# Forget logits as extra columns of the value projection in a hybrid attention layer

**Trace summary.** The page is one execution under the profiler, slowest core; times in us unless marked ns, Lnnn a source line. Parts: engine busy times, 40 slices in busy tenths (PEclk is TensorE's granted clock), DMA queues, the critical chain, the costliest instruction groups (busy, mean ns, idle before and its releaser), DMA issues.

```text
span 460.7 us, 7670 instructions; the slowest of 8 cores (458.8 to 460.7 us)
## 1 busy us (share of the span) xinstructions
PE 452.1 (98%) x2998; PEld 400.9 (87%) x2998; DVE 275.4 (60%) x497; ACT 245.6 (53%) x416; POOL 24.3 (5%) x31
## 2 busy tenths in 40 slices
PE   6999999999999999999999999999999999999996
PEld 6888768888888897999888888998999999999994
DVE  2591425697977996534276565773333667666765
ACT  4790445689888957532263735464043544454463
POOL 1000000220201430000000000000000000000000
PEclk9899999999999999999999999999999999999999
DMA  7873003070202122022025161655999999999981
GB/s 213 269 256 123 2 0 93 3 248 26 92 1 91 46 89 97 1 91 92 1 97 177 64 211 46 189 206 146 309 315 332 294 322 310 322 322 308 325 287 46
DMA packets 21763, 74.45 MB, mean 162 GB/s; under 512 B 2352, under 2 KB 3776, under 8 KB 21728
## 3 DMA queue, kind: packets, MB, share of 16 engines
q1 hardware_dynamic: 19360, 68.91, 46.0%
q10 hardware_dynamic: 2368, 5.06, 3.4%
HBM read 73.40 MB, written 0.56 MB: 161 GB/s over the span
## 4 chain that ended last, share of the span: by engine, by line
PE 87%; DVE 7%; DMA 3%; ACT 2%; issue 1%; SPq 0%; DVEq 0%; ACTq 0%
PE project L424 16%; PE scores L424 15%; PE project L461 6%; PE project L462 6%; PE project L463 6%; PE turn_and_values L844 5%; PE project L429 3%; PE project L431 3%; PE project L430 3%; PE turn_and_values L549 3%; PE scores L535 3%; PE scores L429 2%; PE scores L431 2%; PE scores L430 2%; DVE prob L1355 2%; PE turn_and_values L567 2%
## 5 line engine op out<-in xcount | busy, mean ns | idle before, releaser
L461 PE MATMUL project<-x_split,ring_h 128*128 128x512 f32 x112 | 45.8, 409 | 0.0
L463 PE MATMUL project<-x_split,ring_l 128*128 128x512 f32 x112 | 44.0, 393 | 0.0
L462 PE MATMUL project<-x_split,ring_h 128*128 128x512 f32 x112 | 44.0, 392 | 0.0
L424 PEld LDWEIGHTS project<-own_x_scaled,raw 128*128 128x128 f32 x336 | 39.4, 190 | 3.0 <-DVE prob L1446 1.7
L424 PE MATMUL project<-own_x_scaled,raw 128*128 128x130 f32 x336 | 40.9, 276 | 0.1
L424 PEld LDWEIGHTS scores<-token_scale,raw 128*128 128x128 f32 x336 | 39.2, 190 | 0.7
L424 PE MATMUL scores<-token_scale,raw 128*128 128x130 f32 x336 | 39.7, 274 | 0.0
L1238 ACT ACTIVATE prob<-stage,cols 128x128 f32<-128x128 f32 x44 | 19.3, 486 | 29.3 <-DVE stage L1648 29.3
L429 PE MATMUL project<-ring_h,x_split 128*128 128x256 f32 (+1 forms) x112 | 33.2, 296 | 0.0
L431 PE MATMUL project<-ring_h,x_split 128*128 128x256 f32 (+1 forms) x112 | 32.9, 294 | 0.0
L430 PE MATMUL project<-ring_l,x_split 128*128 128x256 f32 (+1 forms) x112 | 32.9, 294 | 0.0
(11 more groups left out here) (255 smaller groups left out, 1028.4 us busy)
## 6 DMA issues: line engine op xcount, KB each, us to landing
raw<-in_wall SPq DMA_DIRECT2D x105, 512.0 KB, 6.0
attn_out<-in_wall SPq DMA_DIRECT2D x9, 512.0 KB, 6.5
raw<-in_xt SPq DMA_DIRECT2D x8, 512.0 KB, 6.8
cum<-in_wall SPq DMA_DIRECT2D x8, 512.0 KB, 6.0
raw<-neg_cum_forget ACTq DMA_DIRECT2D x4, 512.0 KB, 5.0
cum<-neg_cum_forget ACTq DMA_DIRECT2D x4, 512.0 KB, 5.5
prob<-in_xt ACTq DMA_DIRECT2D x1, 520.0 KB, 4.0
out<-attn_out ACTq DMA_DIRECT2D x1, 256.0 KB, 2.1
```

Of the source, the lines that this page charges most:

```text
L424: mm = pe.matmul(o[:, 0:T], raw[RAW[i]][:, kt * P:(kt + 1) * P], moving[:, kt, :], start=kt == first, stop=kt == last)
L461: pe.matmul(pjb[c], hi[:, kt, :], xh, start=kt == 0, stop=False)
L462: pe.matmul(pjb[c], hi[:, kt, :], xl, start=False, stop=False)
L463: mm = pe.matmul(pjb[c], lo[:, kt, :], xh, start=False, stop=kt == KT - 1)
```

**Starting point.**

- time, median of 3 runs: 463.23 us (463.12 to 463.92)
- time of the profiled execution: 462.49 us
- its span on the slowest core: 460.7 us
- TensorE busy: 452.1 us, 98%
- VectorE busy: 275.4 us, 60%
- ScalarE busy: 245.6 us, 53%
- GpSimd busy: 24.3 us, 5%
- mean granted clock of the slowest core: 0.996
- chain that ended last: TensorE 87%, VectorE 7%, DMA 3%, ScalarE 2%
- broadcast of a row of the bias, 512 KB, issue to landing: 5.5 us (buffer `cum`), 5.0 us (buffer `raw`)
- weight tile, 512 KB, issue to landing: 6.0 us

**Reference program.**

```
h = rms_norm(x, g_mix); proj = h @ w_in                       # D = 1024, S = 1024
q_sb, k_sb, v_sb, q_fx, k_fx, v_fx = slices of proj           # 8 heads of 64 each
q_fx, k_fx = rms_norm(q_fx, g_q), rms_norm(k_fx, g_k)
log_f = log_sigmoid(proj[..., OFF_FORGET:OFF_GATE] + b_forget)   # 8 columns, one for each head
gates = sigmoid(proj[..., OFF_GATE:] + b_gate)

y_sb: z = q k^T / 8; w = exp(log_sigmoid(z) + sum of log_sigmoid(-z) over later keys), strictly causal; w v
y_fx: c = cumsum(log_f); z = q k^T / 8 + c[t] - c[s]; softmax over s <= t; softmax v

x = x + (gates_A * (y_sb @ w_o_sb) + gates_B * (y_fx @ w_o_fx)) @ w_out
h = rms_norm(x, g_ffn); u = causal_conv3(h @ w_up)
x = x + (silu(u_gate) * u_value) @ w_down                     # D_FF = 2816
```

**Modification.** The 8 forget columns of the input projection are appended to the first four heads' value weights of the forgetting heads: the two weight tiles concerned become 128x(4x264) in the ring, their first 256 columns of each group from the weight tile, the last 8 from the constants. `v_fx` for n = 0 to 7 makes 264 columns, and VectorE takes the last 8 out of the bank with scale and bias. After n = 7 the logarithm of the sigmoid is computed with tokens on partitions, for all 8 tiles of 128 tokens at once (128x64). Three shifted additions give, for every tile, the sum of the tiles before it. Two matmuls, one by a triangle of ones and one by all ones, give the running sum with 64 rows (tile, head) of 128 tokens. ScalarE stores it and loads the first two heads' rows; the bias and weights of the first forgetting pair stand later among the value tiles. The early forget matmuls, their chains and the scan are gone.

```diff
+FORGET_W = [WIDX["v", FX, 0], WIDX["v", FX, 1]]
+FORGET_RINGS = [slot_of(w)[1] for w in FORGET_W]
...
-        wf = pt_t[:, 0:5 * KT * H].rearrange("p (k r h) -> p k r h", k=KT, r=5)
...
-        wf_full = cols[:, C_WF:C_WF + KT * H].rearrange("p (k h) -> p k h", k=KT).unsqueeze(2).broadcast_to([P, KT, 4, H])
...
+        ring_wide = [W + 4 * H * (j in FORGET_RINGS) for j in range(RING)]
+        ring_h = [sb(f"ring_h{j}", [P, ring_wide[j]], F32R) for j in range(RING)]
+        ring_l = [sb(f"ring_l{j}", [P, ring_wide[j]], F32R) for j in range(RING)]
...
+        f_at = [4 * T]
+        for n in (TB * H, TB * H, H + TB * H, 2 * H + TB * H, 4 * H + TB * H, P):
+            f_at.append(f_at[-1] + n)
+        f_z, f_ln, f_log, f_sum1, f_sum2, f_pad = (o_t[:, f_at[n]:f_at[n + 1]] for n in range(6))
+        f_cum, f_pad = o_t[0:TB * H, 4 * T:4 * T + P], f_pad[0:TB * H, :]
+        tri = prob_buf[2][:, 0:P]
...
+        def forget_parts(w):
+
+            j = slot_of(w)[1]
+            return (t[j][:].rearrange("p (k n) -> p k n", k=4) for t in (ring_h, ring_l))
+
+        def forget_weights(w):
+
+            i = FORGET_W.index(w)
+            return cols[:, C_WF + 4 * H * i:C_WF + 4 * H * (i + 1)].rearrange("p (k h) -> p k h", k=4)
...
-                if i == ITEM_OF_W[WIDX["k", 2]]:
-
-                    sp.wait_ge(f_dve, 3)
-                    sp.dma_start(cum_dram[:, :], cum[0:H, :]).then_inc(cum_stored, 16)
...
+                    if w in FORGET_W:
+                        hi, lo = forget_parts(w)
+                        pool.tensor_tensor(lo[:, :, 2 * P:], forget_weights(w), hi[:, :, 2 * P:].bitcast(F32), ALU.subtract)
+                        hi, lo = hi[:, :, 0:2 * P], lo[:, :, 0:2 * P]
+                        pool.tensor_tensor(lo, raw[RAW[i]].rearrange("p (k n) -> p k n", k=4), hi.bitcast(F32), ALU.subtract).then_inc(low_g, 1)
+                    else:
+                        pool.tensor_tensor(lo, raw[RAW[i]], hi.bitcast(F32), ALU.subtract).then_inc(low_g, 1)
...
-            def forget(o, c):
-
-
-                for kt in range(KT):
-                    for part in range(2):
-                        mm = pe.matmul(o[0:5 * H, :], wf[:, kt, :, :], xhl[:, kt, part, HALF * c:HALF * c + HALF],
-                                       start=kt == 0 and part == 0, stop=kt == KT - 1 and part == 1)
-                mm.then_inc(forget_done, 1)
...
-                    hi, lo = (a.rearrange("p (k n) -> p k n", k=4)[:, kt % 4, :] for a in parts(w + kt // 4))
-                    mm = v_step(v_fx_bank(n)[:, 0:2 * P], t, kt, hi, lo, kt == 0, kt == KT - 1)
+                    wide = forget_parts(w + kt // 4) if hh == 0 else (a.rearrange("p (k n) -> p k n", k=4) for a in parts(w + kt // 4))
+                    hi, lo = (a[:, kt % 4, :] for a in wide)
+                    mm = v_step(v_fx_bank(n)[:, 0:2 * P + H * (hh == 0)], t, kt, hi, lo, kt == 0, kt == KT - 1)
...
+            def forget_turn():
+
+                pe.wait_ge(f_tri, 1)
+                pe.wait_ge(f_dve, 4)
+                pe.wait_ge(hq_dve, 1)
+                pe.matmul(pv[0:TB * H, 0:P], f_log[:, H:], tri, start=True, stop=False)
+                pe.matmul(pv[0:TB * H, 0:P], f_sum1[:, H:H + TB * H], ones[:], start=False, stop=True).then_inc(f_turned, 1)
...
-            pe.wait_ge(wf_low, 1)
-            pe.wait_ge(col_ln, 1)
-            forget(pv, 0)
...
             for c in range(2):
                 mm = pe.matmul(sc[0][:, HALF * c:HALF * c + HALF], ones[:], prob_buf[2][:, HALF * c:HALF * c + HALF], start=True, stop=True)
             mm.then_inc(row_summed, 1)
-            forget(pjb[1], 1)
...
-                    pe.wait_ge(f_summed, 2)
...
             for n in range(TB, 2 * TB):
                 v_fx(n)
+                if n == TB:
+                    forget_turn()
...
-                        act.activation(parts(w)[0], t, ACT.Copy).then_inc(w_high, 1)
+                        if w in FORGET_W:
+                            hi = list(forget_parts(w))[0]
+                            act.activation(hi[:, :, 2 * P:], forget_weights(w), ACT.Copy)
+                            act.activation(hi[:, :, 0:2 * P], t.rearrange("p (k n) -> p k n", k=4), ACT.Copy).then_inc(w_high, 1)
+                        else:
+                            act.activation(parts(w)[0], t, ACT.Copy).then_inc(w_high, 1)
...
-            act.activation(wf[:, :, 0:4, :], wf_full, ACT.Copy).then_inc(wf_high, 1)
...
-            for c in range(2):
-                act.wait_ge(forget_done, c + 1)
-                act.activation(prob_buf[2][0:H, HALF * c:HALF * c + HALF], (pv, pjb[1])[c][4 * H:5 * H, :], ACT.Copy).then_inc(f_crossed, 1)
-
-            act.wait_ge(f_scaled, 2)
-            act.activation(prob_buf[2][0:H, :], prob_buf[2][0:H, :], ACT.Identity, bias=cols[0:H, C_BF:C_BF + 1]).then_inc(f_act, 1)
-            act.wait_ge(f_act, 1)
-            act.activation(cum[0:H, :], prob_buf[2][0:H, :], ACT.Abs).then_inc(f_act, 1)
-            act.wait_ge(f_act, 2)
-            act.activation(cum[0:H, :], cum[0:H, :], ACT.Exp, scale=-1.0).then_inc(f_act, 1)
             q_out(0)
-            act.wait_ge(f_act, 3)
-            act.activation(cum[0:H, :], cum[0:H, :], ACT.Ln, bias=1.0).then_inc(f_act, 1)
...
-            load_cum(0)
-            load_cum(1)
...
-                if n in (10, 13):
-                    fx_weights(heads_of(PAIRS)[n // 13])
+                if n == TB:
+                    act.wait_ge(f_logit, TB)
+                    act.activation(f_ln, f_z, ACT.Abs).then_inc(f_act, 1)
+                    act.wait_ge(f_act, 1)
+                    act.activation(f_ln, f_ln, ACT.Exp, scale=-1.0).then_inc(f_act, 1)
+                    act.wait_ge(f_act, 2)
+                    act.activation(f_ln, f_ln, ACT.Ln, bias=1.0).then_inc(f_act, 1)
+                if n == TB + 1:
+                    act.wait_ge(cum_done, 1)
+                    act.dma_start(cum_dram.rearrange("h (t s) -> t h s", s=P), f_cum).then_inc(cum_stored, 16)
+                if n == TB + 2:
+                    load_cum(0)
+                    load_cum(1)
+                if n in (13, 14):
+                    fx_weights(heads_of(PAIRS)[n - 13])
                 v_out(FX, n)
...
+                if br == FX and hh == 0:
+                    dve.scalar_tensor_tensor(out=f_z[:, t * H:t * H + H], in0=v_fx_bank(n)[:, 2 * P:2 * P + H], scalar=rcol[:, t:t + 1],
+                                             in1=cols[:, C_BF:C_BF + H], op0=ALU.mult, op1=ALU.add).then_inc(f_logit, 1)
...
-                else:
-                    dve.wait_ge(cum_stored, 16)
...
+            def forget_sums():
+
+                n = TB * H
+                dve.wait_ge(f_act, 3)
+                dve.wait_ge(f_pads, 1)
+                dve.wait_ge(f_logit, TB)
+                dve.scalar_tensor_tensor(out=f_log[:, H:], in0=f_z, scalar=0.0, in1=f_ln, op0=ALU.min, op1=ALU.subtract).then_inc(f_dve, 1)
+                dve.wait_ge(f_dve, 1)
+                dve.tensor_tensor(f_sum1[:, 2 * H:], f_log[:, H:], f_log[:, 0:n], ALU.add).then_inc(f_dve, 1)
+                dve.wait_ge(f_dve, 2)
+                dve.tensor_tensor(f_sum2[:, 4 * H:], f_sum1[:, 2 * H:], f_sum1[:, 0:n], ALU.add).then_inc(f_dve, 1)
+                dve.wait_ge(f_dve, 3)
+                dve.tensor_tensor(f_sum1[:, 2 * H:], f_sum2[:, 4 * H:], f_sum2[:, 0:n], ALU.add).then_inc(f_dve, 1)
 
...
-            for c in range(2):
-                dve.wait_ge(f_crossed, c + 1)
-                logits = prob_buf[2][0:H, HALF * c:HALF * c + HALF]
-                dve.tensor_tensor(logits, (pv, pjb[1])[c][0:H, :], logits, ALU.add).then_inc(f_summed, 1)
-                dve.wait_ge(f_summed, c + 1)
-                dve.tensor_tensor(logits, logits, rms[0:H, HALF * c:HALF * c + HALF], ALU.mult).then_inc(f_scaled, 1)
...
-            dve.wait_ge(f_act, 2)
-            dve.tensor_scalar(prob_buf[2][0:H, :], prob_buf[2][0:H, :], 0.0, None, ALU.min).then_inc(f_dve, 1)
...
-            dve.wait_ge(f_act, 4)
-            dve.wait_ge(f_dve, 1)
-            dve.tensor_tensor_scan(cum[0:H, :], cum[0:H, :], prob_buf[2][0:H, :], 0.0, ALU.add, ALU.subtract).then_inc(f_dve, 1)
-            dve.wait_ge(f_dve, 2)
-            dve.wait_ge(pad_sem, 16)
-            dve.tensor_tensor(cum[0:H, :], cum[0:H, :], o_t[0:H, 0:S], ALU.add).then_inc(f_dve, 1)
...
+                if n == 6:
+                    dve.wait_ge(hq_picked, 1)
+                    dve.tensor_scalar(tri, maskr[:, 0, :].bitcast(F32), 0.0, None, ALU.is_lt).then_inc(f_tri, 1)
+                if n == TB:
+                    forget_sums()
+                if n == TB + 1:
+                    dve.wait_ge(f_turned, 1)
+                    dve.wait_ge(pad_sem, 16)
+                    dve.tensor_tensor(f_cum, f_pad, pv[0:TB * H, 0:P], ALU.subtract).then_inc(cum_done, 1)
+                if n in (12, 13):
+                    fx_bias((a, b)[n - 12])
+                if n in (14, 15):
+                    fx_weights((a, b)[n - 14])
```

(47 more changed lines are left out.)

**Estimate beforehand.** The prediction took TensorE to bound the kernel wherever the change acts: 463.2 - 7.5 (forget matmuls removed) + 0.7 (eight more columns) + 0.4 (turning matmuls) = 456.8 us, range 455.3 to 458.8.

**After the run.** Faster: a run takes 1.1% less time than it did.

| | before | after |
|---|---|---|
| time, median of 6 runs each, measured together | 464.05 us | 459.17 us (458.24 to 461.17) |
| ratio of the times | | 0.9888, 95% interval 0.9866 to 0.9910 |
| time of the profiled execution, its span | 462.49, 460.7 us | 458.25, 456.4 us |
| TensorE busy | 452.1 us | 447.7 us |
| VectorE, ScalarE, GpSimd busy | 275.4, 245.6, 24.3 us | 271.0, 241.1, 23.8 us |

What follows compares the result with a forecast made beforehand.

Steps and rivals of the forecast that it cites:

- TensorE's queue alone counts: From 160 us on TensorE is almost always busy; only its queue's changes sum, ScalarE and VectorE count if opening a wait.
- Removed: 7.5 us: Two runs of 16 forget matmuls, from 52.17 and 62.78 us, leave TensorE's queue: 3.7 and 4.1 us, less 0.3 change-over.
- The new chain hides: Logarithms and sums run under scores and value tile 8; the bias is back by 209 us, needed near 210.5.
- Added: 1.1 us: TensorE's added work: 192 value matmuls of 264 instead of 256 columns, 0.7 us, and two turning matmuls, about 0.4 us.
- eight columns at the slope between two lengths: Value matmuls: from 0.232 us at 512 columns and 0.113 at 256, eight more cost 3.7 ns each, 0.7 us in all.
- 0.4 us for two matmuls: The two turning matmuls, which make the running sum, add about 0.4 us to TensorE's queue.

**Why the prediction was right about the gain and wrong about its size.**

**What the change does to the time.** It takes 32 matmuls of 512 columns out of the queue of the engine that never waits, and that is 7.5 us. It puts 3.1 us back further on, half of it through two small fp32 matmuls. The kernel came out 5.2 us faster by the ratio (0.9888, 0.9866 to 0.9910) and 4.9 by the medians, and 6.4 was forecast. The forecast read 456.8 us off a kernel at 463.2; measured together, the kernel before took 464.05 and the changed one 459.17, just above the forecast range of 455.3 to 458.8. So 0.8 us of the 2.4 us by which it missed is the level of those runs, and 1.5 us is the size of the change. The two parts read from the traces give 4.4 us, at the low end of the interval: the sum was 2 us too good, and the runs came out some 0.5 to 0.8 us better than these parts, which no part of the change accounts for. In the profiled executions the 0.8 us lies in an earlier start of the column sums, ahead of the change, where the cores differ by up to 2.4 us among themselves.

**"TensorE's queue alone counts": right in the main.** It was busy 452.1 of 460.7 us before and 447.7 of 456.4 after. With the forget matmuls alone put back into the changed kernel, it took 467.35 us, 0.78% more than the kernel before, and the first keys started 7.6 us later. The runs show nothing gained from the scan and the long chains that left ScalarE and VectorE. But the step also said that other engines' work counts if it opens a new wait, and one did open: 0.4 us for GpSimd, told below.

**"Removed: 7.5 us": right.** The first query started at 59.42 instead of 66.89 us on the slowest core, and from the column sums to it the way was 7.5 us shorter on every core.

**"The new chain hides": right.** The last shifted sum starts at 191.14 us and the turning matmuls at 193.39; the broadcast of the first head's bias is issued at 197.16, lands at about 201.4 and is used at 203.66. No wait of TensorE has it behind it.

**"Added: 1.1 us": this step failed.** It took eight columns at the slope between two lengths, 0.7 us, and 0.4 us for two matmuls, with no row behind that figure, and nothing for what either does to its neighbours. It was 3.06 us (medians of eight cores), in these parts:

- *The two turning matmuls, forecast at 0.4 us, cost 1.5.* They take 0.58 us themselves. But they are fp32 in a stream of fp32r matmuls, and the seven value tiles behind them, which the change doesn't touch, run at 117.8 ns a matmul instead of 113.3: 168 x 4.5 ns = 0.76 us. The other 0.2 us is change-over: tile 9 as a whole took 122 ns a matmul, 0.1 us more than at 117.8, and the rest was not located. The granted clock is 1.00, the 2.4 GHz level, in both stretches. With an fp32r identity in their place the tiles ran at 113.3 again, and the stretch from tile 8 to the keys took 21.97 us instead of 23.31, 0.2 more than in the kernel before. Two such fp32 matmuls put into the kernel before, together with longer weight buffers, slowed the same tiles there. Why the slow pace stays for 168 matmuls is not shown.
- *Value tiles 0 to 7, forecast at 0.7 us, cost 1.19,* and the forecast cause was a third of it. The eight columns themselves cost 0.36 us (36.81 us with 264 columns, 36.45 with 256 in the same layout). Going back to rows of 256 and dropping the small split operations gives 0.72 more (35.73). Some 0.4 us of that is a wait inside tile 0: GpSimd splits the low parts, and its tiny 128x32 operation ahead of the second weight tile stands still for 2.2 us beside VectorE's scan. These are the rows of both, after:

```profile
148.55 0.24 POOL L428 TENSOR_TENSOR ring_l<-cols,ring_h 128x32 fp32r<-128x32 f32 x1 [9.75 <-ACT ring_h L919]
148.75 2.41 POOL L430 TENSOR_TENSOR ring_l<-raw,ring_h 128x1024 fp32r<-128x1024 f32 x1
151.12 2.22 POOL L428 TENSOR_TENSOR ring_l<-cols,ring_h 128x32 fp32r<-128x32 f32 x1
153.31 2.39 POOL L430 TENSOR_TENSOR ring_l<-raw,ring_h 128x1024 fp32r<-128x1024 f32 x1
```

```profile
141.89 2.29 DVE L1381 TENSOR_TENSOR_SCAN prob<-prob 128x1024 f32<-128x1024 f32 x1
...
149.84 3.46 DVE L1381 TENSOR_TENSOR_SCAN prob<-prob 128x1024 f32<-128x1024 f32 x1
```

  And this is GpSimd's split of the same two weight tiles in the kernel before:

```profile
155.79 6.76 POOL L408 TENSOR_TENSOR ring_l<-raw,ring_h 128x1024 fp32r<-128x1024 f32 x2 [9.68 <-ACT ring_h L896]
```

  The 128x32 operation takes 0.24 us when no scan runs, and here it ends at 153.34, when the scan ends at 153.30. The scan in turn takes 3.46 us instead of 2.29: it began at 149.84, while GpSimd's split was still running, until 151.16. The scan stood in GpSimd's way before as well (two splits in 6.76 us, where one alone takes 2.39), so the change made GpSimd's work only 0.4 us longer (7.15 us from 148.55 to 155.70). There was next to no slack for it: before, the split ended at 162.55, and TensorE came to it at about 162.7. After, TensorE's twelfth and thirteenth matmul of tile 0 start 0.50 us apart instead of 0.12, on all cores 0.50 to 0.53. With rows of 256 and without the small operations it is 0.12 again. The Trainium skill says in "SBUF — State Buffer", section "Who interferes with whom", that a VectorE instruction with two inputs in SBUF contends with a GpSimd instruction that reads SBUF; the trace agrees, with 2.22 us against 0.24.
- *Forecast at nothing, the address of ring slot 2 cost about 0.5 us.* The split weight tiles lie in a ring of three slots, a buffer of 4,096 bytes a partition for the high part and one for the low part of each. The change makes those of slots 1 and 2 4,224 bytes long, so slot 2 starts 128 bytes further on with its high part and 384 with its low part. Key projections whose weights lie there run at 233.3 ns a matmul instead of 228.8, the others at 228.8 as ever: about 0.3 us in all. With the changed kernel's allocations but rows of 256, the second halves of value tiles 1 to 7, which read slot 2 as moving operand, run at 117.8. With the longer allocations in the kernel before, value tiles 0 to 7 took 0.18 us more, and the keys of head pairs 3 and 5 slowed in the same way. The same allocations move the low parts of slots 0 and 1 by 256 bytes and `x_split`, the other operand, by 512, and the keys that read those kept 228.8. So it is not that a buffer moved, but by how much. Why is not shown, nor which part of slot 2 does it.

What of tiles 0 to 7 is the row length of 264 and not GpSimd is about 0.3 us, the 0.72 less the 0.4 of the wait; it was not run by itself.

**What to carry to other kernels.**

On an engine that never waits, work taken out of its queue comes back in full, but what is put in must be priced by what it does to its neighbours too: two fp32 matmuls of 0.58 us in an fp32r stream cost another 0.8 us in matmuls that nobody had changed. Before adding even a tiny operation in front of a producer, read when that producer finished before: here it had less than 0.2 us of slack, and 0.4 us came through. After a buffer is resized, compare the start-to-start pace of untouched matmuls that read the buffers behind it.

**What the runs showed of the hardware.**

- A steady stream of fp32r matmuls has two paces at the same granted clock of 1.00: 113.3 and 117.8 ns for 256 columns, 228.8 and 233.4 for 512 with new weights each time. For 256 columns both appear before the change already, and which of the two differs by tile and core (tile 1: three cores at 113.3 and five at 117.8; tiles 8 to 15: all eight at 113.3).
- The slow pace followed two fp32 matmuls and lasted for all 168 matmuls of tiles 9 to 15; two fp32r matmuls of the same size did not bring it. Value tile 8, which follows a pair of scores, settled at 113.3 in every run.
- The slow pace also goes with a pair of buffers 128 and 384 bytes off their old starts, as stationary operand (keys: 233.3 against 228.8) and as moving operand (values: 117.8 against 113.3), and there it changes in the middle of a tile, with the buffer. Moves of 256 and 512 bytes did not bring it.
- In rows of 264, value tiles 6 and 7 take 118.4 ns a matmul at 256 columns, 120.0 at 260 and 120.8 at 264. The slope between 256 and 512 columns had put 264 at 3.7 ns above 256.
- A GpSimd operation of 128x32 took 2.22 us beside VectorE's scan and 0.24 without it, and the scan took 3.46 us beside GpSimd's split and 2.29 without it.
